# A two-layer diffusion backbone step: four modulation blocks placed elsewhere, and the last expert sums turned channel by channel

## What was changed

Layer 1's blocks (1, 4) and (1, 5) leave its attention stage and are computed at the start of layer 1, beside the first norm (`NORM_MODS`). Both blocks (1, 0) and (1, 1) are now computed and turned at the end of layer 0 and no longer at the start of layer 1; their loads stand ahead of the loads of the expert sums. The shift waits for no modulation at the start of layer 1. The last expert sums go channel chunk by channel chunk and not token tile by token tile, with plain matmuls by the identity and not with transposing ones, the VectorE banks first; VectorE adds each chunk into x as it comes, gives its bank back and reports it by itself.

```diff
--- before.py
+++ after.py
@@ -154,16 +154,17 @@
 UNITS = 2 * KC
 EARLY_UNITS = 6
 START_MODS = [(0, b) for b in (2, 3, 0, 1)]
-ATT_MODS = [[(0, b) for b in range(4, 11)], [(1, b) for b in range(4, 10)]]
+ATT_MODS = [[(0, b) for b in range(4, 11)], [(1, b) for b in range(6, 10)]]
 GAP_MODS = [[(0, 11), (1, 2), (1, 3)], [(1, 10), (1, 11)]]
 TAIL_MODS = [(1, 0), (1, 1)]
+NORM_MODS = [(1, 4), (1, 5)]
 
 
 def attention_fill(l):
 
 
     plan = (("6m7", "8m9", "amb", "cmd", "mem", "mf"),
-            ("6m7", "8m9", "ab", "cmd", "mem", "mf"))[l]
+            ("6m7", "89", "ab", "cd", "mem", "mf"))[l]
     i, steps = 0, []
     for part in plan:
         step = []
@@ -194,7 +195,7 @@
                 take("once")
                 give("once")
 
-        passing(6 + (len(START_MODS) if l == 0 else len(TAIL_MODS)))
+        passing(6 + (len(START_MODS) if l == 0 else len(TAIL_MODS) + len(NORM_MODS)))
 
         def unit(u):
             if u % 8 == 0:
@@ -582,9 +583,9 @@
                 if l == 0:
                     mods(START_MODS)
                 else:
-                    mods(TAIL_MODS[:1])
+                    mods(TAIL_MODS)
                     sums_back()
-                    mods(TAIL_MODS[1:])
+                    mods(NORM_MODS)
                 for b in range(6):
                     columns("w_in", b, min(512, 2944 - 512 * b))
 
@@ -916,9 +917,10 @@
                         mod_block()
                         mod_turned()
                 else:
-                    mod_turned(mod_pair[0])
-                    mod_block()
-                    mod_turned(mod_pair[1])
+                    for _ in NORM_MODS:
+                        mod_block()
+                    for k in range(len(NORM_MODS)):
+                        mod_turned(mod_pair[k])
 
                 for i in range(EARLY):
                     project(i)
@@ -1276,22 +1279,24 @@
                 last_pair_down()
                 if l == 0:
                     mod_block()
+                    mod_turned(mod_pair[0])
                 flush()
                 pe.wait_ge(last_rows_ready, 1).then_inc(last_rows_ready, -1)
-                sums = [(a, a.next()) for _ in range(4)] + [(v, v.next()) for _ in range(4)]
+                sums = [(v, v.next()) for _ in range(4)] + [(a, a.next()) for _ in range(4)]
                 for c, (ring, b) in enumerate(sums):
                     bank, free = (vb[b], vfree[b]) if ring is v else (ab[b], afree[b])
                     pe.wait_ge(free, 1).then_inc(free, -1)
                     for k in range(2):
                         mm(bank[HB * k:HB * k + HB, 0:T], Ylast[:, k, c:D // 2:KC], last_hot, True, False)
-                for t in range(NT):
-                    pe.wait_ge(acc_added, 1).then_inc(acc_added, -1)
-                    for c, (ring, b) in enumerate(sums):
-                        bank, full = (vb[b], vfull[b]) if ring is v else (ab[b], afull[b])
-                        last = nc.tensor.matmul(bank[:, P * t:P * t + P], acc[:, t, c:D:KC], ident, start=False,
-                                                stop=t == NT - 1, is_transpose=True, skip_group_check=True)
-                        if t == NT - 1:
-                            last.then_inc(full, 1)
+                for c, (ring, b) in enumerate(sums):
+                    bank, full = (vb[b], vfull[b]) if ring is v else (ab[b], afull[b])
+                    for t in range(NT):
+                        if c == 0:
+                            pe.wait_ge(acc_added, 1).then_inc(acc_added, -1)
+                        last = mm(bank[:, P * t:P * t + P], acc[:, t, c:D:KC], ident, False, t == NT - 1)
+                    last.then_inc(full, 1)
+                if l == 0:
+                    mod_turned(mod_pair[1])
 
 
         @block.scalar
@@ -1369,8 +1374,9 @@
                         mod_row()
                     warm(ACT.Sigmoid)
                 else:
-                    mod_row(mod_pair[1])
                     warm(ACT.Sigmoid)
+                    for k in range(len(NORM_MODS)):
+                        mod_row(mod_pair[k])
                 act.wait_ge(shift_known, 1).then_inc(shift_known, -1)
                 shift(0)
                 if l == 0:
@@ -1589,7 +1595,8 @@
                     act.dma_start(acc_second[:, t, :].rearrange("p (k n) -> p k n", k=2), acc_now[1][t])\
                         .then_inc(acc_in[t], 16)
                 if l == 0:
-                    mod_row(mod_pair[0])
+                    for k in range(len(TAIL_MODS)):
+                        mod_row(mod_pair[k])
                     warm(ACT.Sqrt)
 
 
@@ -1682,10 +1689,13 @@
                 scales(0)
                 settle()
                 norm(0)
-                for m in START_MODS[2:] if l == 0 else TAIL_MODS:
-                    modulated(*m)
+                if l == 0:
+                    modulated(*START_MODS[2])
+                    modulated(*START_MODS[3])
                 tell(shift_known)
                 if l > 0:
+                    for m in NORM_MODS:
+                        modulated(*m)
                     vec.memset(c_("first"), 1.0)
                     settle()
                     vec.memset(c_("first")[:, 0:2 * T:CH], 0.0)
@@ -1935,7 +1945,7 @@
                 tell(merged_ready)
                 scales(1)
 
-                def residual(s):
+                def residual(s, take=empty):
 
                     for c in range(KC):
                         def add(o):
@@ -1943,7 +1953,7 @@
                                                      ALU.mult, ALU.add)
                             return vec.scalar_tensor_tensor(xT[:, c, P:T], o[:, P:T], mT[:, l, s, c, 1:2], xT[:, c, P:T],
                                                             ALU.mult, ALU.add)
-                        empty(add)
+                        take(add)
                         tell(x_ready)
 
                 residual(2)
@@ -2133,29 +2143,28 @@
                 for k in range(2):
                     out_rows(k, Ylast[:, k, :])
                 tell(last_rows_ready)
+                if l == 0:
+                    modulated(*TAIL_MODS[0])
                 for t in range(NT):
                     dve.wait_ge(acc_in[t], 32).then_inc(acc_in[t], -32)
                     vec.tensor_tensor(acc[:, t, :], acc[:, t, :], acc_second[:, t, :], ALU.add)
                     tell(acc_added)
                 spare = Cursor(range(NBANK))
+                for _ in TAIL_MODS if l == 0 else ():
+                    spare.next()
+                left = list(range(KC))
+
+                def take_sum(add):
+                    c = left.pop(0)
+                    if c < KC // 2:
+                        return empty(add)
+                    b = spare.next()
+                    dve.wait_ge(afull[b], 1).then_inc(afull[b], -1)
+                    add(ab[b]).then_inc(afree[b], 1)
+
+                residual(5, take_sum)
                 if l == 0:
-                    spare.next()
-                for c in range(KC):
-                    if c < KC // 2:
-                        b = spare.next()
-                        bank, full = ab[b], afull[b]
-                    else:
-                        b = v.next()
-                        bank, full = vb[b], vfull[b]
-                    dve.wait_ge(full, 1).then_inc(full, -1)
-                    vec.scalar_tensor_tensor(xT[:, c, 0:P], bank[:, 0:P], mT[:, l, 5, c, 0:1], xT[:, c, 0:P],
-                                             ALU.mult, ALU.add)
-                    vec.scalar_tensor_tensor(xT[:, c, P:T], bank[:, P:T], mT[:, l, 5, c, 1:2], xT[:, c, P:T],
-                                             ALU.mult, ALU.add).then_inc(x_ready, 1)
-                settle()
-                for b in range(NBANK):
-                    dve.sem_inc(afree[b], 1)
-                    dve.sem_inc(vfree[b], 1)
+                    modulated(*TAIL_MODS[1])
             tell(y_ready)
 
 
```

## The computation

```python
D_MODEL, DEPTH = 1024, 2      # 128 context tokens and 256 latent tokens, T = 384 in all

def trunk_layer(x, cvec, lw, lb, ctx):
    sh1, sc1, g1, sh2, sc2, g2 = modulation(cvec, lw['w_mod'], lw['b_mod'])   # silu(cvec) @ w_mod + b_mod
    h = rms_norm(x, lw['norm1_g']) * (1 + sc1) + sh1
    (aq, af_f, af_b, ai, ag, bq, bk, bv, cu, dq, dk, dv) = _split(h @ lw['w_in'], IN_SIZES)
    ...     # y_a gated recurrence, y_b window attention, y_c pooling, y_d neighbourhood attention
    g_a, g_b, g_c, g_d = jnp.split(jax.nn.sigmoid(h @ lw['w_mgate'] + lw['b_mgate']), N_BRANCH, axis=-1)
    merged = g_a * (y_a @ wb_a) + g_b * (y_b @ wb_b) + g_c * (y_c @ wb_c) + g_d * (y_d @ wb_d)
    x = x + g1 * (merged @ lw['w_out'])
    h2 = rms_norm(x, lw['norm2_g']) * (1 + sc2) + sh2
    x = x + g2 * moe(h2, ...)     # 32 experts, 4 chosen for each token, and a shared one
```

## Where the time went without the edit

| | before |
|---|---|
| median of 3 runs | 1761.9 us (1756.0 to 1764.46) |
| profiled execution, its own time | 1756.0 us |
| its span in the trace | 1754.2 us |
| mean granted TensorE clock | 0.968 |
| PE (TensorE matmul) busy | 1599.3 us, 91% |
| PEld (TensorE weight load) busy | 994.1 us, 57% |
| DVE (VectorE) busy | 517.3 us, 29% |
| ACT (ScalarE) busy | 428.7 us, 24% |
| POOL (GpSimd) busy | 219.6 us, 13% |
| DMA | 385.81 MB, mean 220 GB/s |

### One profiled run, no edit

One profiled execution on the slowest core, in us unless ns is written; L12 is line 12 of the kernel. 1 busy time (PEld: TensorE's weight loads), 2 busy tenths in 40 slices (PEclk: granted clock), 3 DMA queues, 4 the chain that ended last, 5 costly groups with the idle time before them and its releaser, 6 DMA issues. The chain is left out here.

```text
span 1754.2 us, 26178 instructions
## 1 busy us (share of the span) xinstructions
PE 1599.3 (91%) x8960; PEld 994.1 (57%) x8960; DVE 517.3 (29%) x1309; ACT 428.7 (24%) x943; POOL 219.6 (13%) x182
## 2 busy tenths in 40 slices
PE   5999989999999997888879999899999999878896
PEld 3665556655676554455446556566558655545553
DVE  2055654411124111111232557542111331111113
ACT  3153324510122111111132342443001311111110
POOL 0003200000002132232100022000000022231320
PEclk8999999999999999999989999999999899999998
DMA  9512235452427999999882124436132299999994
GB/s 360 207 60 97 55 128 174 168 174 96 144 105 271 329 383 392 366 364 389 304 293 84 34 88 99 154 118 230 48 144 97 81 358 363 388 378 328 384 391 170
DMA packets 166112, 385.81 MB, mean 220 GB/s; under 512 B 21020, under 2 KB 58908, under 8 KB 165536
## 3 DMA queue, kind: packets, MB, share of 16 engines
q1 hardware_dynamic: 140976, 340.28, 52.3%
q0 software_dynamic: 16992, 24.96, 5.9%
q10 hardware_dynamic: 8016, 18.90, 2.9%
HBM read 372.27 MB, written 31.98 MB: 230 GB/s over the span
## 5 line engine op out<-in xcount | busy, mean ns | idle before, releaser
L785 PE MATMUL ab<-hT,slot 128*128 128x384 f32 x1344 | 452.9, 493 | 11.7 <-PEq L813 7.3
L785 PEld LDWEIGHTS ab<-hT,slot 128*128 128x128 f32 x1344 | 255.8, 192 | 196.4 <-issue 28.7
L785 PE MATMUL vb<-slot,arena 128*64 128x256 f32 x2560 | 307.1, 395 | 63.0 <-PEq L835 63.0
L785 PEld LDWEIGHTS vb<-slot,arena 128*64 128x64 f32 x2560 | 204.1, 142 | 148.9 <-issue 84.4
L687 POOL DMA_INDIRECT expert_sums<-arena,sum_index x72 | 112.9, 1568 | 361.8 <-POOLq L686 181.7
L2086 DVE SCALAR_TENSOR_TENSOR arena<-vb,unit_gate,arena 128x128 f32<-128x128 f32 x80 | 28.0, 350 | 386.5 <-DVEq L2085 386.5
L785 PE MATMUL ab<-slot,hT 128*128 128x384 f32 (+1 forms) x384 | 118.1, 463 | 0.0
L1534 ACT ACTIVATE arena<-vb 128x128 f32<-128x128 f32 x92 | 25.5, 277 | 362.1 <-ACTq L1533 362.1
L785 PE MATMUL vb<-nat,arena 128*64 128x512 f32 (+1 forms) x480 | 110.9, 539 | 1.8 <-PEq L952 1.2
L1405 ACT ACTIVATE con<-ab,sm 128x384 f32<-128x384 f32 x64 | 37.3, 582 | 279.0 <-ACTq L1304 278.9
L819 PEld LDWEIGHTS ab<-con,arena 128*128 128x128 f32 x532 | 59.5, 144 | 80.3 <-issue 79.1
(11 more groups left out here) (271 smaller groups left out, 1483.2 us busy)
## 6 DMA issues: line engine op xcount, KB each, us to landing
slot<-in_w_up SPq DMA_DIRECT2D x64, 2048.0 KB
slot<-in_w_mod SPq DMA_DIRECT2D x24, 2048.0 KB
slot<-in_w_mgate SPq DMA_DIRECT2D x32, 1024.0 KB
nat<-in_w_down SPq DMA_DIRECT2D x32, 1024.0 KB, 17.0
slot<-in_w_in SPq DMA_DIRECT2D x10, 2048.0 KB
arena<-in_w_down SPq DMA_DIRECT2D x16, 1024.0 KB
hT<-in_w_down SPq DMA_DIRECT2D x16, 1024.0 KB, 20.2
slot<-in_w_out SPq DMA_DIRECT2D x4, 2048.0 KB
```

The source lines that it names most:

```text
L785: i = nc.tensor.matmul(out, lhsT, rhs, start=start, stop=stop, skip_group_check=True)
```

## Expected

The prediction took TensorE to set the pace at both places where the change acts. Its terms, -5.4 us in layer 1's attention, -2.4 in layer 0's tail and about zero in layer 1's tail, gave 1761.9 to 1754 us, range 1748 to 1761.

## Measured

Run time went up by 0.56%.

| | before | changed |
|---|---|---|
| median, 7 runs each | 1758.59 us (1756.0 to 1764.46) | 1768.89 us (1766.64 to 1772.16) |
| ratio | | 1.0056, interval [1.004, 1.0073] |
| profiled span | 1754.2 us | 1764.8 us |
| PE busy | 1599.3 us | 1619.8 us |
| PEld busy | 994.1 us | 1016.0 us |

The change made the kernel slower by 0.56%, about 10 us. The 48 new records are the 24 last products of each layer, two records for each product instead of one; they and the other moves add 20.5 us of PE time. Profiled executions differ ahead of the change as well: in the seven traces of this document the last turning of a hidden row in layer 0 starts between 863.45 and 871.34 us.

What follows compares the result with a forecast made beforehand.

Steps and rivals of the forecast that it cites:

- The relief of the attention: Layer 1's attention: two modulation blocks and two turnings leave a stage where TensorE's matmuls run almost without gap, -5.4 us.
- the hiding of two blocks at the start of layer 1: Before layer 1's projection: two blocks and two turnings, about 5.6 us, fit TensorE's 5.78 us idle; extra 1.9 us hidden.
- The step that failed: Last expert sums, layer 0's tail: plain 128-column product about 0.22 us, so 24 take 5.2 us against 2.7 for transposes.
- The wait ahead of the mean square: Layer 0's tail: 5.00 us wait for all residual updates goes, banks being freed singly; mean square until about 890.4, not 892.5.
- The blocks in layer 0's tail: Block ahead of the last pair fills a 1.07 us wait, delays by 0.8; one turning before the last sums costs about 1 us.
- The late weights I named as the danger: Slower side, chance 0.05: two more 2 MB loads delay the first input-projection weights, 10 us projection stall; 1764 with slower products.
- The slower plain products: Named beside the late weights on the slower side: plain products on the path cost more than priced; together 1764 us.
- The tail of layer 1: Updates start about 1.4 us sooner but each, with its own drain, takes about 0.9 us instead of 0.65; about zero.
- the forecast's sum for layer 0: Layer 0's tail: TensorE busy with sums until 884.2, turning until 885.1, mean square until about 890.4; -2.4 us in all.

## Looking back

### Why the prediction was wrong

The forecast was 1754 us, a gain of about 8; measured was a ratio of 1.0056 at medians of 1758.59 and 1768.89 us, a loss of about 10. The relief of the attention and the hiding of two blocks at the start of layer 1 came as forecast; the rest was wrong in three steps. The boundary below is the stretch from the last turning of a hidden row in layer 0 to layer 1's projection, 39.56 us before and 48.43 in the changed kernel.

**The main cause is the plain fp32 product in place of the transposing one.** With that operation alone changed, the kernel took 1769.7 us against 1759.66, ratio 1.0054 [1.0034, 1.0074], a loss as large as that of the whole change. Put back within the changed kernel, the transposing product took the ratio from 1.0056 [1.004, 1.0073] to 1.0015 [1.0002, 1.0029], the medians from 1768.89 to 1764.22 us. The step that failed is its price: I took a plain 128-column product as a third of a 384-column one, 0.22 us. It measured 0.48 us, two records of 0.24 each, against one record of 0.12 for the transposing product. So 24 products cost 11.4 us against about 3, and where the layer ends it shows as 12.81 us from the first product to the store of x against 8.50, where I had counted zero.

The column count was not what went wrong. The gated recurrence has plain fp32 products of the same size, 128x128 weights and 128 moving columns, and they do come at the price I took: four of them, eight records, have their weights loaded in 0.97 us at the full clock (kernel before; it is the same in the changed one):

```profile
131.90 0.97 PEld L785 LDWEIGHTS vb<-nat,arena 128*128 128x128 f32 x8 [0.45 <-issue]
131.93 1.13 PE L785 MATMUL vb<-nat,arena 128*128 128x128 f32 x8 [0.29 <-PEq L952]
```

In the tail the weights are every eighth element of a row (`acc[:, t, c:D:KC]`), and 24 weight loads take 5.78 us without a gap. One load, in ns (least, median, most), in the changed kernel's tail, and below it that of the transposing product before, which reads the same strided data:

```profile
L786 PEld LDWEIGHTS vb<-con,yT x48: 312/335/336, 886.6 to 1751.9; 128*128 128x128 f32 x48
L1291 PEld LDWEIGHTS ab<-con,yT x24: 187/193/207, 877.7 to 1742.3; 128*128 128x128 f32 x24
```

The page of the kernel before held a hint: its output projection also takes plain weights at every eighth element, and its loads average 314 ns against 192 in the input projection, where they lie side by side:

```profile
L785 PEld LDWEIGHTS ab<-hT,slot 128*128 128x128 f32 x1344 | 255.8, 192 | 196.4 <-issue 28.7
L785 PEld LDWEIGHTS vb<-merged,slot 128*128 128x128 f32 x256 | 80.1, 314 | 7.6 <-issue 5.3
```

A third group with such weights, the last pair's rows with 64 weight columns, has loads of 197 ns where other loads of 64 columns have 137 (medians, changed kernel). In the output projection the long load hides behind 384 moving columns; 128 leave less to hide it. In the tail PEld is busy all the time at the full clock (changed kernel; columns: busy time and count of PE, PEld, DVE, ACT, POOL, then granted clock, DMA share, GB/s):

```profile
890.00:894.00 4.00, 4.00 (x18) 4.00 (x18) 2.06 (x6) 1.45 (x3) 0.00 (x0) 1.00 1.06 380
```

That the stride is the reason is read from these rows and was not tried by a run of its own. The Trainium skill states in "FP8 and Floating Point Precision", section "TensorE Precision Notes", that true fp32 makes 4 passes through the array, and in "TensorE: Matmul & The Clock Gate", section "Terms", that its transpose mode is 4 times faster for fp32. The records do not show the passes. The measured 0.48 against 0.12 us is a factor of four, but against the 0.22 to 0.24 us of the recurrence's plain products the 0.12 us is a factor of two, so the agreement rests in part on the slower weight loads.

**The wait ahead of the mean square was not won.** I had read the 5.00 us wait as one for all eight updates and expected it to go once banks came back one by one. It is a wait for one bank. The change also let VectorE's banks take the first four chunks, and so the mean square's bank was the seventh of eight to be given back. In the changed kernel the slow products hid this; with transposing matmuls and both blocks behind the last pair, TensorE stood 4.00 us, and the mean square began at 892.21, right after the seventh update ended at 891.91. With ScalarE's banks first that wait was gone (the turning then waited 2.65 us for a VectorE bank), and the time was 1758.07 us, 0.9994 [0.9972, 1.0016] of the kernel before; without this reordering the ratio was 1.0018 [1.0001, 1.0034], so the gain in time is not shown, only the wait's going.

**The blocks in layer 0's tail were not nearly free.** I counted a block in a wait of 1.07 us, a delay of 0.8, and a turning of 1 us. Put ahead of the last pair, the block came before its weights: TensorE waited 3.88 us, its clock fell, and the block took 3.64 us, so the last pair of experts (the last down products of the layer) started 7.74 us after the last turning of a hidden row instead of 1.36. The loading was not late: the kernel before reaches this block only behind the last pair, at 869.98, 6.5 us after that turning, while in the changed kernel the weights held TensorE until 870.45, 4.1 us after it. The granted clock in the changed kernel:

```profile
866.00:870.00 4.00, 0.30 (x1) 0.14 (x1) 1.22 (x7) 0.28 (x1) 0.00 (x0) 0.68 0.68 222
870.00:874.00 4.00, 3.52 (x16) 0.68 (x16) 0.00 (x0) 0.00 (x0) 0.00 (x0) 0.50 0.64 164
```

It fell from 0.68 in a stretch with 0.30 us of work to 0.50 in the next, where the block ran. The last pair then took 3.7 us, and 5.2 in the trace of the kernel before, but that is no gain of the change: with nothing ahead of it but the old wait of 1.07 us it took 3.65 us in two later traces and 5.3 in two others. Which clock it gets differs between executions.

With both blocks behind the last pair the boundary was 1.45 us shorter with plain products and 1.48 us shorter with transposing ones; with the last pair's own time taken out (5.28 us against 3.74, and 3.65 against 4.36), 3.0 and 0.8. The time does not resolve this: the ratio was 1.0032 [1.0015, 1.0048] against 1.0056 [1.004, 1.0073] with plain products, 1.0018 against 1.0015 with transposing ones. Even so, the block and the turning added to this tail stood openly on the path. From the start of the last pair to its rows going into the banks it was 11.07 us with them and 5.94 us without, both with the last pair at the full clock: +5.1 us, a block of 1.92, a turning of 1.05 and 2.25 us of waiting for the second block's weights. I had counted about 1.8. It is also as much as the attention stage gave back, so by these traces moving the blocks won nothing on balance.

**The attention was relieved as forecast.** Two blocks and two turnings fewer were priced at 5.4 us; from projection to the last block it is 304.2 us before and 299.3 in the changed kernel, -4.9. The five kernels with the blocks moved took 297.8 to 299.6 us there, the two without 304.2 and 303.4. The blocks were hidden at the start of layer 1 as said: from ScalarE's reading of the mean square to the projection it is 10.30 us now and was 10.41.

**The late weights I named as the danger did not come.** The first input-projection weights were not late; TensorE's wait there is 4.75 us against 5.78. The slower plain products, named beside it as a part of the same danger, are what came.

**Two smaller terms.** The tail of layer 1 was counted as zero at 0.9 us for each update with its own drain; with transposing products in the changed order the updates came 0.99 us apart and the tail took 9.02 us against 8.50, so +0.5. And the forecast's sum for layer 0 is half a microsecond short by its own terms: 877.71 with 0.8, 1 and 5.2 added is 884.7, not 884.2.

The sum after the last turning of layer 0, by the two traces: +8.9 at the boundary, -4.9 in the attention, -0.5 behind it, +4.3 in layer 1's tail, +7.7 us. What stays open is how the 8.9 divides exactly. In the trace it is +6.4 up to the last pair, -0.4 up to its rows (a turning of 1.05 us more, 1.5 us less for the last pair's clock), +4.4 from the first of the last products to the mean square, and -1.4 in a mean square that now runs at the full clock, but these hide one another: with the transposing matmuls back the 4.4 went wholly, yet the mean square behind its wait ran at the lower clock (7.62 us instead of 5.41), and the boundary fell by 2.5 only. Whether the blocks are best left out of this tail altogether was not tried, nor was a plain product with weights that lie side by side.

### What to carry to other kernels

Price an fp32 matmul by a row of its own kind, with the same reading pattern of the weights as well as the same shape: here the same 128x128 by 128 product cost 0.22 to 0.24 us with weights side by side and 0.48 with every eighth element. Turn fp32 data with the transposing form: 0.12 us here, on the same strided data. Before counting on a bank that comes back early, count in which place of the giving order the next user's own bank stands. Before moving work into a short wait, compare the landing of its operands with the time of its new place; a wait there can cost the lower clock too. Before booking a faster stretch to a change, look whether the same code runs at both clocks in other executions.

### What the runs showed of the hardware

- A plain fp32 product with 128x128 weights that lie side by side costs about 0.24 us with two moving columns (eight records in 0.95 us), 0.22 to 0.24 with 128 (eight weight loads in 0.97 us) and 0.65 with 384 (eight in 5.16 us, the distance of ScalarE's reads in the projection): flat up to 128 columns. With weights at every eighth element the load record is 335 ns instead of about 190, and the product with 128 columns costs 0.48 us. The transposing product of the same strided data keeps its load at 193 ns and costs 0.12 us.
- TensorE's granted clock was at 0.50 (1.2 GHz) after idle stretches of 3.1 to 4.2 us in the tails of the changed kernels: a block of 1.92 us took 3.64, and a mean square of 5.41 us, partly at the lower clock, took 7.62 and 8.21.
- The same code behind the same wait of 1.07 us can get either clock: the last pair of layer 0 took 5.2 to 5.4 us in three traces and 3.65 in two.
- VectorE's separate drain and report for each chunk cost 0.34 us: updates came 0.99 us apart with it (with transposing matmuls), 0.65 without.
